# A decoder trunk step: layer norms folded into the products behind them, the first group reordered, the odd stage rebuilt

### Which function is being tuned?

```python
def layer_norm(x, g, b):
    mu = jnp.mean(x, -1, keepdims=True); var = jnp.mean(jnp.square(x - mu), -1, keepdims=True)
    return (x - mu) * lax.rsqrt(var + LN_EPS) * g + b

def sq_relu_mlp(x, w1, w2): return jnp.square(jax.nn.relu(x @ w1)) @ w2      # 2048 -> 8192 -> 2048

def odd_mixer(x, ...):                                                       # layer 1
    pin, uv = jnp.split(x @ w_in, [512], axis=-1)                            # 512 | 1536 + 1536
    u, v = jnp.split(jax.nn.gelu(uv), 2, axis=-1)
    y_pool = pool_mix(concatenate([pool_prev, pin]))   # (mean of the last 2, 4, 8, 16 rows - row) @ pool_w * scale
    vn = layer_norm(v in 4 groups of 384 channels)
    y_sgu = u * (tril(sgu_w) @ vn + sgu_b)             # over chunks of 128 tokens
    return concatenate([y_pool, y_sgu]) @ w_out

for layer in (0, 1):
    x = layer_norm(ALPHA * x + (even_mixer, odd_mixer)[layer](x), ...)       # even_mixer: paged sparse attention, convolution
    x = layer_norm(ALPHA * x + sq_relu_mlp(x, w1, w2), ...)
```

### What was edited?

- The three norms between stages become `fold`: sums and squares over the first two groups of the stage give a shift, the products behind run on the centred, gain-scaled but not yet normalised input, with two more columns (gain and bias of the norm) in `xhi` and `xlo`. `evict` on VectorE applies the mean and the inverse root to each PSUM bank; ScalarE adds the bias column in its Relu, Gelu or Identity. The exact x for the residual is worked out by `whole` during the next groups. The last norm stays as it was, under other names.
- The odd groups run in the order pool, v (three), u (three). v's sample rows are one block of 128 x 384, its norms two instructions each, and pool, v and mixing hang on hooks inside the groups; six pairs of mixing products stand at six places of the last group.
- At the start x comes in quarters between the weight pieces, the constants wait for the first piece, and page scaling and splits change places.

```diff
-            sp.dma_start(x[:].rearrange("p k t -> p (k t)"), io.x).then_inc(s.x_in, 16)
             for p in range(4):
+                sp.dma_start(x[:, 4 * p:4 * p + 4, :]..., io.x[:, 4 * p * NT:(4 * p + 4) * NT]).then_inc((s.x_in, s.x1_in, s.x2_in, s.x3_in)[p], 16)
                 weights(0, p)
...
             pool.dma_start(ptab[:], io.ptab).then_inc(s.ptab_in, 16)
+            pool.wait_ge(s.raw0, 16)
             pool.dma_start(const[:], io.const).then_inc(s.const_in, 16)
...
             dve.wait_ge(s.const_in, 48)
-            split(0, 1)
             page_scale(0, 0)
+            page_scale(0, 1)
             split(0, 2)
-            page_scale(0, 1)
             page_scale(0, 2)
+            page_scale(0, 3)
             split(0, 3)
...
+            def shift_hook(L):           # after piece 0 of the third group
+                        mm(psm[:, 0, 0:NT], ones, s1[:], start=True, stop=True).then_inc(s.z_mean, 1)
+            def total_hook(L):           # in piece 1 of the next stage's first group
+                        pe.wait_ge(s.z_part, L + 1)
+                        mm(psm[:, 0, 0:NT], ones, s1[:], start=True, stop=True)
+                        mm(psm[:, 1, 0:NT], ones, s2[:], start=True, stop=True).then_inc(s.z_tot, 1)
...
-            group(G_EOUT + 3, xhi, xlo, None, mean_hook(0))
-            norm(0)
+            group(G_EOUT + 2, xhi, xlo, None, shift_hook(0))
+            group(G_EOUT + 3, xhi, xlo)
...
+                group(G0, xhi, xlo, (s.x_ready, xbase), total_hook(L - 1), WX)      # WX = NT + 2
...
+            def evict(G, n, count):
+                dve.wait_ge(s.bank_done, 4 * G + n + 1)
+                V.tensor_copy(gb[:, n, :], psa[:, n, NT:NT + 2]).then_inc(s.gb_done, 1)
+                dve.wait_ge(s.gb_done, count)
+                V.scalar_tensor_tensor(stage[:, n, :], mean[:], gb[:, n, 0:1], psa[:, n, 0:NT], ALU.mult, ALU.add).then_inc(s.bank_free, 1)
+                dve.wait_ge(s.bank_free, 4 * G + n + 1)
+                V.tensor_tensor(stage[:, n, :], stage[:, n, :], rstd[:], ALU.mult).then_inc(s.ev_done, 1)
+            def whole(L, i):
+                v = yacc[:, 4 * i:4 * i + 4, :]
+                step(V.tensor_tensor(v, v, along(mean, 4), ALU.add))
+                V.tensor_tensor(v, v, along(rstd, 4), ALU.mult).then_inc(s.z_norm, 1)
...
+                split(G3, 2)             # fold on VectorE, in the last group of the stage
+                low(0)
...
+                split(G3, 3)
+                low(4)
+                split(Gn, 0)
+                low(8)
+                for n in range(4):
+                    dve.wait_ge(s.bank_done, 4 * G3 + n + 1)
+                    V.tensor_tensor(yacc[:, 12 + n, :], psa[:, n, 0:NT], yacc[:, 12 + n, :], ALU.add).then_inc(s.bank_free, 1)
+                split(Gn, 1)
...
+                V.tensor_tensor(s2[:], s2[:], sq[:, 12, :], ALU.add).then_inc(s.z_part, 1)
+                low(12)
...
-            v_rows(2, 0)
-            v_rows(2, 1)
-            for g in range(4):
-                pe.wait_ge(s.pool_d, g + 1)
...
+            MIX_AT = ((0, 1), (0, 2), (0, 3), (1, 2), (1, 3), (2, 2))
+            for n in range(3):
+                group(G_OIN + 2 + n, xhi, xlo, None, v_hook(n), WX)
+            group(G_OIN + 5, xhi, xlo, None, pool_hook, WX)
+            group(G_OIN + 6, xhi, xlo, None, mix_hook, WX)
...
+            def v_norm(part, t):
+                step(V.scalar_tensor_tensor(v, v, bst[:, i, 6:7], g, ALU.subtract, ALU.mult))
+                return V.scalar_tensor_tensor(v, v, bst[:, i, 7:8], b, ALU.mult, ALU.add)
```

More of the change, by code:

```diff
@@ L125, in build @@
         s2 = new("s2", [128, NT])
+        a_yacc, a_sq = new.at["yacc"], new.at["sq"]
         CHUNKS = ((0, 2), (2, 2), (4, 4), (8, 4), (12, 4))
@@ L412, in group @@
                             wl = wlo[:, p % 2, 512 * kk + 128 * n:512 * kk + 128 * n + 128]
[L413 to L416, removed]
+                            out = psa[:, n, 0:w]
+                            mm(out, wh, hi[:, k, 0:w], start=(k == 0), stop=False)
+                            mm(out, wh, lo[:, k, 0:w], start=False, stop=False)
+                            last = mm(out, wl, hi[:, k, 0:w], start=False, stop=(k == KT - 1))
                         if p == 3:
@@ L911, in _, with pool_hook @@
[L911 to L921, removed]
-                last.then_inc(s.mix_mm, 1)
+            def pool_hook(p, c):
+                if p == 0 and c == 3:
+                    pe.wait_ge(s.pool_d, 4)
+                    pe.wait_ge(s.vcopied, 7)
+                    for g in range(4):
+                        last = mm(psm[:, g, 0:NT], pw[:, g, :], pd[:, g, :], start=True, stop=True)
+                    last.then_inc(s.pool_mm, 1)
@@ new lines, in mixing, with mix_hook @@
+            def mixing(i):
+                if i >= 3:
+                    pe.wait_ge(s.mix_ev, 2 * i - 4)
+                for n in (2 * i, 2 * i + 1):
+                    for t in range(2):
+                        c = 256 * (n % 2) + 128 * t
+                        last = mm(psm[:, (0, 1, 3)[i % 3], c:c + 128], vtok[:, t, 128 * n:128 * n + 128], wst[:, n // 3, :],
+                                  start=True, stop=True)
+                last.then_inc(s.mix_mm, 1)
+            def mix_hook(p, c):
+                if (p, c) == (0, 1):
+                    pe.wait_ge(s.wst_done, 1)
+                    pe.wait_ge(s.vn_done, 1)
+                    pe.wait_ge(s.cat_src, 16)
+                    for n in range(12):
+                        r = 32 * (n // 3) + 24
+                        last = mm(psm[:, 2, 8 * n:8 * n + 8], vsam[:, 128 * (n % 3):128 * (n % 3) + 128], ident[:, r:r + 8],
+                                  start=True, stop=True)
+                    last.then_inc(s.sgs_tr, 1)
+                if (p, c) in MIX_AT:
+                    mixing(MIX_AT.index((p, c)))
@@ L928, in _ @@
-            norm(2)
+            group(G_OOUT + 1, xhi, xlo)
+            group(G_OOUT + 2, xhi, xlo, None, shift_hook(2))
+            group(G_OOUT + 3, xhi, xlo)
             mlp(G_MLP1, 3, 80, 65)
@@ L1185, in first_groups @@
                 for i in range(4):
-                    residual(i)
+                    residual(i, x, scale)
                 split(G0 + 1, 0)
                 split(G0 + 1, 1)
[L1189 to L1197, removed]
+                later(G0 + 1)
+                split(G0 + 2, 0)
@@ new lines, in first_groups, with gain, fold, high @@
+                split(G0 + 2, 1)
+            first_groups(G_EOUT, 8, ALPHA)
+            def gain(L, k):
+                return Pm("ln", 32 * L + k, 32 * L + k + 1)
+            def fold(L):
+                G2 = (G_MLP0, G_OIN, G_MLP1)[L] - 2
+                G3, Gn = G2 + 1, G2 + 2
+                def high(k0):
+                    act.wait_ge(s.z_cent, 4 * L + 4)
+                    for k in range(k0, k0 + 4):
+                        A(xhi[:, k, 0:NT], yacc[:, k, :], ACT.Identity, scale=gain(L, k)).then_inc(s.z_hi, 1)
+                later(G2)
+                A(xhi[:, :, NT:NT + 2], Pm("ln", 32 * L, 32 * L + 32).rearrange("p (a k) -> p k a", a=2), ACT.Copy).then_inc(s.z_edge, 1)
+                for i in range(2):
+                    act.wait_ge(s.z_cent, 4 * L + i + 1)
+                    A(sq[:, 4 * i:4 * i + 4, :], yacc[:, 4 * i:4 * i + 4, :], ACT.Square).then_inc(s.z_sq, 1)
+                split(G3, 0)
+                split(G3, 1)
+                split(G3, 2)
+                act.wait_ge(s.piece_done, 3 * G3 + 1)
+                high(0)
+                act.wait_ge(s.bank_free, 4 * G2 + 4)
+                A(sq[:, 8:12, :], yacc[:, 8:12, :], ACT.Square).then_inc(s.z_sq, 1)
+                split(G3, 3)
+                high(4)
+                split(Gn, 0)
+                high(8)
+                for n in range(3):
+                    act.wait_ge(s.bank_free, 4 * G3 + n + 1)
+                    A(sq[:, 12 + n, :], yacc[:, 12 + n, :], ACT.Square).then_inc(s.z_sq, 1)
+                split(Gn, 1)
+                act.wait_ge(s.bank_free, 4 * G3 + 4)
+                A(sq[:, 15, :], yacc[:, 15, :], ACT.Square).then_inc(s.z_sq, 1)
+                high(12)
@@ new lines, in spread_root, with whole @@
+            def spread_root(L, Gn):
+                split(Gn, 2)
+                root((2, 3, 6)[L], rstd[:])
+                split(Gn, 3)
+            def whole(L, i, dst, done):
+                act.wait_ge(s.z_norm, 4 * L + i + 1)
+                for k in range(4 * i, 4 * i + 4):
+                    ins = A(dst[:, k, :], yacc[:, k, :], ACT.Identity, scale=alph[:, 32 * L + k:32 * L + k + 1],
+                            bias=alph[:, 32 * L + 16 + k:32 * L + 17 + k])
+                    if done is s.x_fin:
+                        ins.then_inc(done, 1)
+                if done is not s.x_fin:
+                    ins.then_inc(done, 1)
@@ new lines, in norm, with later_with, hidden @@
+                        A(x[:, k, :], yacc[:, k, :], ACT.Identity, scale=gain(3, k),
```

(229 more changed lines are left out.)

496 lines of the change are left out of this document (252 added, 244 removed).

### What does the profiler show before the change?

One profiled execution on the slowest core, in us unless ns is written; L12 is line 12 of the kernel. 1 busy time (PEld: TensorE's weight loads), 2 busy tenths in 40 slices (PEclk: granted clock), 3 DMA queues, 4 the chain that ended last, 5 costly groups with the idle time before them and its releaser, 6 DMA issues.

```text
span 2639.1 us, 51324 instructions
## 1 busy us (share of the span) xinstructions
PE 2441.2 (93%) x20534; PEld 2279.2 (86%) x20534; DVE 1472.7 (56%) x1695; ACT 991.0 (38%) x1117; POOL 87.0 (3%) x169
## 2 busy tenths in 40 slices
PE   4999998888979999999999799679899999999996
PEld 3778871577979999999999799569799999999996
DVE  3677777556665454445455644666654544444556
ACT  2233330344354344343343444233543443443433
POOL 0000013230000000000000000000000000000000
PEclk8999995888989999999999899879899999999998
DMA  7788779787535555555544354324355455455451
GB/s 284 256 311 311 267 196 267 249 262 262 177 136 200 209 199 203 186 204 200 208 181 176 128 203 175 128 77 176 113 182 183 175 182 183 175 182 184 175 182 75
DMA packets 99715, 515.98 MB, mean 196 GB/s; under 512 B 12824, under 2 KB 21048, under 8 KB 52512
## 3 DMA queue, kind: packets, MB, share of 16 engines
q1 hardware_dynamic: 88992, 467.90, 50.2%
q0 software_dynamic: 10624, 46.72, 5.4%
HBM read 508.17 MB, written 18.95 MB: 200 GB/s over the span
## 4 chain that ended last, share of the span: by engine, by line
PE 83%; DVE 8%; DMA 3%; ACT 2%; issue 2%; SPq 0%; POOL 0%; POOLq 0%; ACTq 0%; DVEq 0%
PE psa L414 25%; PE psa L415 24%; PE psa L416 24%; DVE wlo L1320 2%; DMA page<-in_cmp 2%; PE psa L577 2%; PE psm L450 1%; ACT whi L946 1%; PE psm L770 1%; PE psa L749 1%; DMA kbuf<-in_selk 1%; DVE yacc L1815 1%; PE psm L602 1%; DVE page L1336 1%; PE psa L602 1%
## 5 line engine op out<-in xcount | busy, mean ns | idle before, releaser
L1320 DVE TENSOR_TENSOR wlo<-wraw,whi 128x2048 fp32r<-128x2048 f32 x356 | 816.2, 2293 | 934.6 <-ACT whi L946 934.4
L414 PE MATMUL psa<-xhi,whi 128*128 128x264 f32 x3632 | 1050.4, 289 | 57.8 <-DVE xlo L1811 23.3
L946 ACT ACTIVATE whi<-wraw 128x2048 fp32r<-128x2048 f32 x356 | 681.5, 1914 | 1116.3 <-PE psa L416 1114.9
L415 PE MATMUL psa<-xlo,whi 128*128 128x264 f32 x3632 | 1041.0, 287 | 0.0
L416 PE MATMUL psa<-xhi,wlo 128*128 128x264 f32 x3632 | 1036.3, 285 | 0.0
L414 PEld LDWEIGHTS psa<-xhi,whi 128*128 128x128 f32 x3632 | 692.4, 191 | 95.0 <-issue 84.4
L415 PEld LDWEIGHTS psa<-xlo,whi 128*128 128x128 f32 x3632 | 692.5, 191 | 0.1
L416 PEld LDWEIGHTS psa<-xhi,wlo 128*128 128x128 f32 x3632 | 690.9, 190 | 0.0
L414 PE MATMUL psa<-hhi,whi 128*128 128x264 f32 x2048 | 582.6, 284 | 0.0
L415 PE MATMUL psa<-hlo,whi 128*128 128x264 f32 x2048 | 582.1, 284 | 0.0
L416 PE MATMUL psa<-hhi,wlo 128*128 128x264 f32 x2048 | 580.1, 283 | 0.0
(11 more groups left out here) (351 smaller groups left out, 1214.2 us busy)
## 6 DMA issues: line engine op xcount, KB each, us to landing
wraw<-in_w SPq DMA_DIRECT2D x356, 1024.0 KB, 4.8
page<-in_cmp SPq DMA_DIRECT2D x128, 384.0 KB, 4.8
kbuf<-in_selk SPq DMA_DIRECT2D x64, 192.0 KB, 5.5
kbuf<-in_selk POOLq DMA_DIRECT2D x64, 192.0 KB, 5.6
vbuf<-in_selv SPq DMA_DIRECT2D x64, 192.0 KB, 3.9
vbuf<-in_selv POOLq DMA_DIRECT2D x64, 192.0 KB, 4.0
o_win<-in_win POOLq DMA_DIRECT2D x8, 1533.0 KB, 7.7
kbuf<-in_wink SPq DMA_DIRECT2D x8, 768.0 KB, 6.6
```

The costliest lines, as they stand in the source:

```text
L414: mm(out, wh, hi[:, k, :], start=(k == 0), stop=False)
L415: mm(out, wh, lo[:, k, :], start=False, stop=False)
L946: A(whi[:, p % 2, :], wraw[:, p, :], ACT.Copy).then_inc(s.hi_ready, 1)
L1320: V.tensor_tensor(wlo[:, p % 2, :], wraw[:, p, :], whi[:, p % 2, :].bitcast(F32), ALU.subtract).then_inc(s.lo_ready, 1)
```

### How fast was the old version?

| | us |
|---|---|
| median of 3 (2643.64 to 2649.97) | 2644.81 |
| the profiled execution's own time | 2640.75 |
| its span in the trace | 2639.1 |
| TensorE busy with products | 2441.2 (93%) |
| VectorE busy | 1472.7 (56%) |
| ScalarE busy | 991.0 (38%) |
| products of TensorE in 1560 to 1580, inside the odd projection | 167 in 20 us |
| the split of a piece, ScalarE and VectorE | 1.91 and 2.29 |

### What happened to the run time?

The edit saved 4.2% of the run time.

The changed kernel takes 2533.33 us (median of 4, 2528.72 to 2544.1) against 2644.22 us (2642.27 to 2649.97): ratio 0.958, 95% interval 0.955 to 0.9611. The profiled execution took 2528.85 us.

What follows compares the result with a forecast made beforehand. TensorE was taken to bound the kernel in its weight groups, losing time where it stands still. Norms 57 + odd stage 46 + start 20 - columns 7 = 116 us off 2644.8, about 2530 us, range 2500 to 2570.

Steps and rivals of the forecast that it cites:

- Norms: Three of four norms: folded, the next group runs while statistics are worked out; 69 us, 57 us net of late hand-overs.
- late hand-overs: At the three folded norms: 4 us each allowed, as the group ahead carries nearly as much VectorE work as it lasts.
- Odd stage: Last transposes to output group, 57.9 us: pool sums, norms, mixing go between weight groups; 46 us after 4 products, 8 waits.
- Start: Kernel start: quarters bring the first product about 5 us forward, scaling two pages ahead splits most page waits; 20 us together.
- Two more columns: In 39 groups of 192 products: two extra columns at 0.12/264 us a column cost 7 us.
- The feared way to the other side: Longer eviction hands back banks late in all 39 groups, 3.2 us each, returning 125 us: 2654 us; slower given 0.03.

### Why was the prediction right, and where it was not?

The main cause: TensorE no longer stands still at three norms and at the end of the odd stage, where vector work now runs beside weight products. Of the 112.1 us by which the span fell, 101.8 us are time without products; from 640 us to the last norm TensorE's waits fell from 97.4 to 6.2 us. The time, 2533.33 us, lies 3 us from the 2530 forecast, but this is partly luck: the gain at the norms was put 11 us too low and the cost of the columns 9 us too low, which nearly cancel, and two other terms came out near for other reasons than given.

- **Norms: 57 us forecast, 68.0 measured (23.4, 21.3, 23.3).** The mechanism was right. With TensorE held at each of the three until the root was out, and folding otherwise kept, 42.3 us came back and the kernel took 2573.02 us; so that much is products running beside the statistics, and the other 25.7 us are, by difference, work that folding took off the path behind the root. The step that failed is the 4 us a norm set aside for late hand-overs, because the group ahead seemed full on VectorE: the next group starts after a wait of 0.6 us or less.
- **Odd stage: 46 us forecast, 46.1 measured**, from the last weight split of the stage's first group to that of its second output group, 254.6 to 208.5 us. Sizes inside the term were off: products in the weight stream were put at 4 us, and the 24 small ones and the mixing alone take 9; waits were put at 8 us, and 4.5 are left. Not all of the gain lies at the end of the stage: its second group alone went from 28.2 to 24.3 us, as TensorE before had waited there 1.7 us for ScalarE's copies of the pool channels, with a granted clock of 0.66 from 1543 to 1548 us, which the forecast did not count. What pays is not where the mixing stands: with all of it behind the seventh group the stretch took 209.2 us. With v's statistics and norms moved there too it took 236.0 us and the kernel 2557.85 us. So 26.8 us come of v's norms beside products, and 18.6 us remain even with them bare.
- **Start: 20 us forecast, 17.7 measured**, 5 of it put down to the input's quarters and the rest to the order of page scaling and splits. Without the new order the quarters and the late constants gain nothing: with the old order, and both of them kept, the fourth weight split of group 1 ended at 103.5 us against 84.6 changed and 102.3 before. The new order without quarters was not tried. The first product came at 11.3 us instead of 17.4 and then TensorE waited 8.8 us for the first page, whose reduction starts at 25.05 us in both, so the earlier start ahead of a wait that did not move was worth nothing. The waits for pages fell only from 21.0 to 15.9 us in the first 100 us, 8.8 of it new. All waits up to that split fell from 38.4 to 26.9 us; the other 6.2 of the 17.7 us go, by difference, with the granted clock, on average 0.73 from 30 to 75 us before, while TensorE paused up to 6.1 us for pages, and 1.00 changed.
- **Two more columns: 7 us forecast, 16 measured.** The step that failed is the price in proportion, 0.12/264 us a column, with nothing for the rows of the input, which the two columns lengthen from 1056 to 1064 bytes. A hidden group (192 products, one of the 16 that make an MLP's hidden channels) took 23.29 us before and 23.70 changed, 0.41 in place of 0.17 us, and 39 groups make 16 us. Of these groups 28 lie in the stretches of the two MLPs, which lost 12.7 us in all; the gains of the norms and the odd stage are net of the others. Most of the 0.41 goes with the rows: an output group of the changed kernel, still with 264 columns, took 23.55 us, and the two columns add about 0.15, near their proportion. With rows padded to 272 elements (1088 bytes) it is the other way round: 23.25 us with 264 columns in either kind of group and 23.85 us with 266, which is 0.60 us for two columns, 3.1 ns a product (0.60/192), where 2/264 of 121.3 ns (23.29/192) is 0.9 ns. The Trainium skill, in "TensorE: Matmul & The Clock Gate", section "Back-to-back issue gap", gives the isolated gap of products at full clock as N/2.4 + 2.5 ns. An estimate by that page is 0.83 ns for two columns, 0.16 us a group; the 0.15 us with rows of 1064 bytes agree with it, the 0.60 us with rows of 1088 bytes do not, and there the measurement decides.
- **The feared way to the other side**, VectorE's three eviction steps handing back PSUM banks late by 3.2 us in 39 groups, did not happen: groups without the two columns, with rows of 272, took 23.25 us with all three steps, and product groups stayed at 23.30 us.
- **Not in the sum:** the attention, which the change does not touch, took 4.9 us longer in the trace after; in six variants with the same attention it took 285.6 to 301.9 us. The output groups lost 2.2 us and the projection ahead of the attention 1.7. With them the measured terms close: 68.0 + 46.1 + 17.7 - 12.7 - 4.9 - 2.2 - 1.7 = 110.3 us at the last split, of 112.1 over the span.

### What carries over to other kernels?

Where one engine is busy nearly all the time, find the stretches in which it stands still and ask for each which vector work could run beside the products on either side; what had to be hidden here was v's norms and the layer norms' statistics, while the exact places of a few products hardly mattered. A gain by an earlier start counts only up to the next wait that stays. When the width of an operand changes, its row length often changes with it: take the price per product from traced groups with the same width and the same row length rather than by proportion.

### What did the runs show that was not expected?

The time of a full group of 192 products depended on columns and on row length together:

| columns | row in bytes | group, us | where |
|---|---|---|---|
| 264 | 1056 | 23.29 | before, hidden groups and third output group of layer 0 |
| 264 | 1064 | 23.55 | changed, second output group of layer 0 |
| 264 | 1088 | 23.25 | rows of 272 elements, second output group of layer 0; hidden groups without the two columns |
| 266 | 1064 | 23.70 | changed, hidden groups |
| 266 | 1088 | 23.85 | rows of 272 elements, hidden groups |

So 264 columns cost 0.3 us more with rows of 1064 bytes, and 266 columns cost 0.15 us less with them than with rows of 1088. The Trainium skill, "SBUF — State Buffer", section "Specifications (TRN2)", gives SBUF lines of 16 bytes and a penalty for each crossing to a new one; 1064 is no multiple of 16, while 1056 and 1088 are. That agrees with the first three rows of the table. By an estimate from that page, 266 elements are 1064 bytes or 66.5 lines, so that they end inside a line with either row length. Why they cost more with the padded rows, and not the same, stays open.
